# Sums of squares by three contiguous additions instead of one strided sum

## The edit

Where one instruction summed eight tiles of 256 columns, reading them with a stride, three now add contiguous halves: 1024 columns onto 1024, then 512 onto 512, then 256 and 256 into the result. The first two write into the tile of squares. `link` gives an instruction a semaphore and lets VectorE wait for it before the next one.

```diff
             def over_features(i, sq):
-                return dve.tensor_reduce(sq_sum[:, L * i:L * i + L], sq.rearrange("p k l -> p l k"), AX.X, ALU.add)
+                flat = sq.rearrange("p k l -> p (k l)")
+                link(dve.tensor_tensor(flat[:, 0:4 * L], flat[:, 0:4 * L], flat[:, 4 * L:8 * L], ALU.add))
+                link(dve.tensor_tensor(flat[:, 0:2 * L], flat[:, 0:2 * L], flat[:, 2 * L:4 * L], ALU.add))
+                return dve.tensor_tensor(sq_sum[:, L * i:L * i + L], flat[:, 0:L], flat[:, L:2 * L], ALU.add)
```

## What the kernel has to compute

```python
def rmsnorm(x, g):
    x32 = x.astype(jnp.float32)
    y = x32 * lax.rsqrt(jnp.mean(x32 * x32, axis=-1, keepdims=True) + RMS_EPS)
    return (y * g.astype(jnp.float32)).astype(x.dtype)

def second_block(x, ...):
    for i in range(DEPTH_2):
        h = rmsnorm(x, norm_mix[i])
        ...                       # x = x + attention(h)
        h = rmsnorm(x, norm_ffn[i])
        x = x + swiglu(h, w_gate[i], w_up[i], w_down[i])
    return rmsnorm(x, norm_final)
```

## Where the time went without the edit

| | before |
|---|---|
| median of three runs | 1570.35 us (1566.29 to 1573.41) |
| the profiled execution: its time, its span | 1564.88 us, 1563.0 us |
| TensorE busy | 1317.6 us, 84% of the span |
| VectorE busy | 639.7 us, 41% |
| ScalarE busy | 498.4 us, 32% |
| granted clock of TensorE, mean | 0.925 |
| span cut at 800 to 830 us: TensorE busy, clock | 28.04 us of 30, 1.00 |
| span cut at 1360 to 1380 us: TensorE busy, clock | 18.16 us of 20, 1.00 |

### One profiled run, no edit

The page is one execution under the profiler, slowest core; times in us unless marked ns, Lnnn a source line. Parts: engine busy times, 40 slices in busy tenths (PEclk is TensorE's granted clock), DMA queues, the critical chain, the costliest instruction groups (busy, mean ns, idle before and its releaser), DMA issues.

```text
span 1563.0 us, 22568 instructions
## 1 busy us (share of the span) xinstructions
PE 1317.6 (84%) x9346; PEld 968.9 (62%) x9346; DVE 639.7 (41%) x913; ACT 498.4 (32%) x757; POOL 103.1 (7%) x115
## 2 busy tenths in 40 slices
PE   5999899976655565655689999999999999999998
PEld 1468665731111111101186999999999987999997
DVE  4324545430100100100187575556545447565654
ACT  2423532320000000000157544345343437444443
POOL 0000011000000000000017000000000007000000
PEclk9999999888886967887799999999999999999999
DMA  9433536969999999999952356655666751355562
GB/s 354 156 108 83 161 135 242 413 275 416 420 419 419 420 419 419 420 419 419 384 186 63 109 174 196 189 167 162 194 190 184 205 171 55 97 165 172 178 205 74
DMA packets 136870, 376.55 MB, mean 241 GB/s; under 512 B 8392, under 2 KB 55929, under 8 KB 136608
## 3 DMA queue, kind: packets, MB, share of 16 engines
q1 hardware_dynamic: 134952, 373.81, 66.1%
q10 hardware_dynamic: 1848, 1.74, 0.3%
HBM read 373.42 MB, written 1.05 MB: 240 GB/s over the span
## 4 chain that ended last, share of the span: by engine, by line
PE 62%; DMA 20%; DVE 9%; ACT 4%; SPq 3%; issue 1%; POOL 1%; DVEq 0%; ACTq 0%
PE psum L1849 14%; PE psum L1851 14%; PE psum L1850 14%; DMA ring<-in_w_up 6%; DMA ring<-in_w_down 6%; DMA work<-in_w_gate 5%; PE psum L2139 4%; SPq L542 3%; DMA tokens<-in_w_down 1%; DVE parts L1496 1%; DVE route L1527 1%; POOL work L719 1%; PE psum L1870 1%; PE psum L2236 1%; PE psum L2011 1%
## 5 line engine op out<-in xcount | busy, mean ns | idle before, releaser
L1849 PE MATMUL psum<-parts 128*128 128x256 f32 (+1 forms) x1672 | 496.0, 297 | 12.9 <-DVE parts L1502 9.2
L1850 PE MATMUL psum<-parts 128*128 128x256 f32 (+1 forms) x1672 | 493.7, 295 | 0.0
L1851 PE MATMUL psum<-parts 128*128 128x256 f32 (+1 forms) x1672 | 493.4, 295 | 0.0
L1496 DVE TENSOR_TENSOR parts<-ring,parts 128x1024 fp32r<-128x1024 f32 x232 | 280.8, 1227 | 168.4 <-ACT parts L988 167.7
L1849 PEld LDWEIGHTS psum<-parts 128*128 128x128 f32 x1672 | 321.0, 192 | 24.4 <-issue 13.5
L1850 PEld LDWEIGHTS psum<-parts 128*128 128x128 f32 x1672 | 321.1, 192 | 7.3 <-issue 0.2
L1851 PEld LDWEIGHTS psum<-parts 128*128 128x128 f32 x1672 | 321.0, 192 | 7.3
L988 ACT CAST parts<-ring 128x1024 fp32r<-128x1024 f32 x232 | 239.8, 1045 | 248.2 <-PE psum L1851 211.5
L2139 PE MATMUL psum<-ring,work 128*32 128x512 f32 x512 | 87.8, 823 | 64.8 <-DMA ring<-in_w_up 34.3
L978 ACT ACTIVATE work<-psum 128x1024 f32<-128x1024 f32 x4 | 4.1, 1023 | 381.9 <-PE psum L2139 381.9
L2139 PE MATMUL psum<-work 128*32 128x512 f32 x512 | 83.8, 796 | 48.5 <-DMA work<-in_w_gate 29.3
(11 more groups left out here) (341 smaller groups left out, 1444.5 us busy)
## 6 DMA issues: line engine op xcount, KB each, us to landing
ring<-in_w_qkv_b SPq DMA_DIRECT2D x72, 512.0 KB, 4.3
work<-in_w_gate SPq DMA_DIRECT2D x16, 2048.0 KB, 23.0
ring<-in_w_up SPq DMA_DIRECT2D x16, 2048.0 KB, 23.4
ring<-in_w_ada SPq DMA_DIRECT2D x48, 512.0 KB, 8.2
work<-in_w_down SPq DMA_DIRECT2D x12, 2048.0 KB, 23.1
ring<-in_w_gate SPq DMA_DIRECT2D x44, 512.0 KB, 4.0
ring<-in_w_up SPq DMA_DIRECT2D x44, 512.0 KB, 5.4
ring<-in_w_down SPq DMA_DIRECT2D x44, 512.0 KB, 4.3
```

The lines of the kernel that those rows point to most:

```text
L1496: dve.tensor_tensor(part_of(lo_slots, t, n), ring[:, slot_2(t), 0:n], part_of(hi_slots, t, n), ALU.subtract).then_inc(lo_ready, 1)
L1849: pe.matmul(out, lhsT[0], rhs[0], start=start, stop=False, skip_group_check=True)
L1850: pe.matmul(out, lhsT[0], rhs[1], start=False, stop=False, skip_group_check=True)
L1851: return pe.matmul(out, lhsT[1], rhs[0], start=False, stop=stop, skip_group_check=True)
```

## Forecast, written ahead of the run

TensorE was taken to set the pace from about 790 us on, VectorE mattering only where TensorE waits for it. Gains of 1.4 and 1.8 us, together 3.2, taken from 1570.35 gave 1567.2 us, range 1562.5 to 1571.5.

## On the chip

New time over old: 0.9971, so close to no change.

| | before | after |
|---|---|---|
| median (22 runs each) | 1568.27 us (1560.51 to 1574.57) | 1563.9 us (1555.74 to 1569.54) |
| ratio after to before, 95% interval | | 0.9971 (0.9958 to 0.9985) |
| span of the profiled execution | 1563.0 us | 1560.4 us |
| TensorE, VectorE busy | 1317.6, 639.7 us | 1311.6, 631.7 us |

The account below looks back on a forecast made before the run.

Parts of the forecast that it names:

- The price of the additions: On VectorE, three additions were to take 2.5 us in place of 3.9, saving 1.45 per sum, 7 us in all.
- the 0.1 us put down for the two links: In each sum on VectorE, linking the three additions was to cost some 0.1 us, counted within the 2.5 us.
- the named way to a slower kernel: In-place additions, each waiting for the last, at twice the rows' price: 5.0 us a sum, 1575.9 us for the kernel.
- The first place: Sums before the first attention: pair ends 2.9 us earlier, ScalarE's cast limits; about 1.4 of TensorE's 1.47 us wait go.
- the term of the three later places: TensorE's waits, 0.5 us in all for the sum and 0.43 at each next weight tile, go: 1.8 us.
- most of VectorE's saving does not reach the end: Of 7 us saved on VectorE, only 3.2 us were to shorten the kernel, where TensorE waits for its results.
- The size against the scatter: The whole kernel's gain of 3.2 us, 0.2%, was to lie within the scatter of three runs, 1566.29 to 1573.41.

## Review

### Why the prediction was right in its direction and short in its size

The main cause of the 4.5 us (ratio 0.9971, 0.9958 to 0.9985) is that TensorE stopped in four places behind a result that the strided sum held up on VectorE, and no longer does. Cut into four stages, one with each place, the traces give 1.2 to 1.4 us up to the end of the first attention, 1.5 in the first feed-forward part, 1.0 in the dilated attention and 0.9 from there to the end, with scatter of the first stage and dips of TensorE's clock taken out: 4.6 to 4.8 us. The prediction said 3.2.

- **The price of the additions** was said to be 2.5 us in place of 3.9. It is 2.34 us by their durations (1.23, 0.69 and 0.43); a sum takes 2.33 us from its start to the next instruction, where it took 3.84, so the 0.1 us put down for the two links isn't there. Adding in place cost nothing extra; the named way to a slower kernel, additions at twice that price, did not come. The Trainium skill, "VectorE: DVE Perf Modes", section on the TRN2 errata, gives (N + 151) / 0.96 ns for a float32 addition of N elements; that makes an estimate of 1224, 691 and 424 ns, and the trace agrees (1226, 692, 425).
- **The first place**, the pair of sums before the first attention, was said to give 1.4 us and not 2.9, since the fourth low part (of a weight tile) that VectorE makes behind the sums must wait for ScalarE's cast. Right in its mechanism, and in its size to 0.2 us: VectorE now waits 0.42 us for that cast, and TensorE's wait of 1.47 us for the norm's reciprocal root has gone. With the additions here alone the stage took 98.71 us. With the pair strided and the additions in the later places it took 100.10, and 99.93 in another kernel with the pair strided, so the gain is 1.2 to 1.4 us. With most of the additions' work left out the fourth low part started no earlier (15.04 us into the stage against 15.01), so the cast does set the limit. The kernel before took 100.58 in its own trace, where ScalarE's squares came late and the sums started 5.54 us into the stage instead of 5.08. In the trace after they came later still, the sums started at 6.45, and it cost nothing, as the cast set the limit; so where the squares are late the change can give more than 1.4 us.
- **The step that failed is the term of the three later places**, "0.5 + 3 x 0.43 = 1.8 us". It read TensorE's stop at each as 0.43 us in front of one matmul, and 0.5 us in all in front of the weight loads for the sum, 0.6 us a place. They gave 1.5, 1.0 and 0.9, so 3.4 us. Two things were missed. First, matmuls overlap: after the change the next product starts 0.36 us before the two matmuls of the sum end (1092.73 against 1092.49 + 0.60), where before it started 0.43 us behind their end, and the idle time shows the second number alone. By the starts of the products this place took 1.62 us before and 0.67 after, 0.95 us less, and the two others 0.92 less each. Second, in the first feed-forward part TensorE also waited 0.5 us for the first low part of the hidden layer, which waits for the root and so for the sum. That wait stood in the trace before; the prediction's sum left it out. With the additions in the first place alone it was there, with them in the later places alone it was gone.
- **That most of VectorE's saving does not reach the end** held: with four fifths of the additions' work left out as well, some 9 us less of VectorE, the four stages together took 772.25 us instead of 772.47. The stops were gone already. That it is the stop and not VectorE's time was shown the other way too: with the sum strided as before, but the low parts of two more weight tiles made ahead of it in the dilated attention, that stage took 282.04 us against 283.06 with the old order and the same dips of the clock: the same 1.0 us.
- **The size against the scatter.** The prediction called 3.2 us lost in the scatter of three runs. Single runs of either kernel spread over 14 us; 22 of each give an interval clear of 1. The forecast of 1567.2 us missed the measured 1563.9 by 3.3: the gain was 1.2 us larger than said, and 2.1 us come from the starting point, a median of three before (1570.35) that is 1568.27 with 22 runs.

Still open: the 0.2 us that the sum's last addition alone gives in the first feed-forward part, and why the granted clock dips in some executions and not in others. In the dilated attention the traces with a strided sum there had one, two and two dips, those with the additions one, none and one (the last with the last addition only), at 1.5 us each. So few traces can't exclude that the change has a part in it; the 4.5 us of the 22 runs can be had without one, as the stages give 4.6 to 4.8 with the dips taken out, but their interval (2.4 to 6.6) leaves room for it.

### What to carry to other kernels

Look for the engine that sets the pace and for where it stands behind this operation; the saving of the other engine counts only up to the length of those stops, and may be had as well by putting what the first engine needs next ahead of it. Read a stop of a pipelined engine from start to start, against the same place without a stop: the idle time beside one matmul showed less than half of it. Follow a result to its second consumer, as the root that comes after the sum had a wait of its own much later. And where a change is worth 0.3%, compare traces stage by stage, and each stage in several traces of like clock: a single pair of spans gave 2.6 us, its changed stages 5.2, and with the scatter of the first one taken out 4.6 to 4.8.

### What the runs showed of the hardware

- A float32 sum over eight tiles with a stride of 256 elements takes 3.92 us for 2048 elements read, 1.9 ns per element; an addition of two contiguous halves takes 1.23 us for 1024 results. Whether the stride or the reduction makes it dear was not tried.
- The granted clock of TensorE dipped to 0.91 or 0.92 over 20 us in up to two stretches of the dilated attention, at the same places in some executions and not in others, for 1.5 us each. TensorE was busy for 18.1 to 18.5 of the 20 us in these stretches with a dip and without.
- After a stop of 7.8 us TensorE's clock was at 0.50, the 1.2 GHz level, for the 5 us in which it resumed, and at 0.64 over the next 5; doubling the sums cost 22.3 us for 17.5 us more of VectorE's busy time (657.2 against 639.7). After stops of 3.6 us it was 0.70 to 0.76 over the 5 us in which TensorE resumed. The short stops that the change removed, 1.6 us and less, left the clock at 1.00. The Trainium skill, "TensorE: Matmul & The Clock Gate", section "What's actually happening", says that being throttled is the default and that activity releases it; the rows agree, with 1.00 ahead of the stop and 0.50 behind it.
